# TensorE fillers, a twice-folded state scan and earlier tile evictions in a one-core decoder layer step

**Trace summary.** How to read it: one execution, slowest core, us unless ns; L and a number is a source line. 1 busy time by engine, 2 the same in 40 slices (tenths; PEclk the granted TensorE clock), 3 DMA queues, 4 the chain that set the end, 5 groups by cost and what they waited for, 6 DMA issues and landing times.

```text
span 3243.7 us, 40867 instructions
## 1 busy us (share of the span) xinstructions
PE 3015.3 (93%) x16417; PEld 2296.3 (71%) x16417; DVE 1391.6 (43%) x2253; ACT 886.8 (27%) x1291; POOL 342.2 (11%) x296
## 2 busy tenths in 40 slices
PE   6899999989788889899699999999999999999997
PEld 1566667745565555688588888888888888888876
DVE  2522212257434334576533443334433344433568
ACT  1311111244133224244421222212222122221224
POOL 1100000152012110012110000000000000000110
PEclk9999999879699889899799999999999999999999
DMA  9766666255579999765222222222222222223352
GB/s 337 232 203 200 193 199 161 68 70 172 134 235 340 352 352 365 288 197 176 85 78 89 81 79 89 79 85 85 78 83 81 89 80 85 78 78 111 99 163 89
DMA packets 249905, 497.64 MB, mean 153 GB/s; under 512 B 48707, under 2 KB 59187, under 8 KB 247979
## 3 DMA queue, kind: packets, MB, share of 16 engines
q1 hardware_dynamic: 239188, 456.38, 44.7%
q0 software_dynamic: 10528, 38.64, 4.0%
HBM read 473.54 MB, written 21.37 MB: 153 GB/s over the span
## 4 chain that ended last, share of the span: by engine, by line
PE 54%; DVE 4%; issue 1%; ACT 1%; DMA 0%; DVEq 0%; ACTq 0%; SPq 0%
PE ps L327 8%; PE ps L329 8%; PE ps L328 8%; PE ps L322 7%; PE ps L323 7%; PE ps L324 7%; PE ps L332 4%; PE ps L331 4%; DMA raw<-in_w_down 0%; DVE xlo L2171 0%; DVE yt L2492 0%; DVE yt L2703 0%; DVE yt L2482 0%; DVE yt L2641 0%; DVE yt L2640 0%
## 5 line engine op out<-in xcount | busy, mean ns | idle before, releaser
L294 DVE TENSOR_TENSOR wlo<-raw,whi 128x1024 fp32r<-128x1024 f32 x361 | 452.5, 1255 | 887.3 <-ACT whi L289 887.1
L289 ACT ACTIVATE whi<-raw 128x1024 fp32r<-128x1024 f32 x361 | 380.9, 1056 | 1169.5 <-PE ps L332 1090.9
L322 PE MATMUL ps<-xhi,whi 128*128 128x512 f32 x1408 | 553.7, 393 | 14.4 <-DVE kT L2849 4.5
L324 PE MATMUL ps<-xhi,wlo 128*128 128x512 f32 x1408 | 549.3, 390 | 0.0
L323 PE MATMUL ps<-xlo,whi 128*128 128x512 f32 x1408 | 549.3, 390 | 0.0
L327 PE MATMUL ps<-whi,rhi 128*128 128x512 f32 x960 | 376.1, 392 | 5.0 <-DVE rsm L2627 3.9
L329 PE MATMUL ps<-wlo,rhi 128*128 128x512 f32 x960 | 374.4, 390 | 0.0
L328 PE MATMUL ps<-whi,rlo 128*128 128x512 f32 x960 | 374.3, 390 | 0.0
L322 PEld LDWEIGHTS ps<-xhi,whi 128*128 128x128 f32 x1408 | 265.2, 188 | 86.1 <-issue 27.9
L324 PEld LDWEIGHTS ps<-xhi,wlo 128*128 128x128 f32 x1408 | 265.2, 188 | 55.9
L323 PEld LDWEIGHTS ps<-xlo,whi 128*128 128x128 f32 x1408 | 265.4, 189 | 54.0
(11 more groups left out here) (536 smaller groups left out, 3600.0 us busy)
## 6 DMA issues: line engine op xcount, KB each, us to landing
pg<-in_cache_k SPq DMA_DIRECT2D x128, 512.0 KB, 8.1
pg<-in_cache_v SPq DMA_DIRECT2D x128, 512.0 KB, 5.6
raw<-in_w_up SPq DMA_DIRECT2D x128, 512.0 KB, 3.6
raw<-in_w_down SPq DMA_DIRECT2D x128, 512.0 KB, 3.8
adr<-in_w_ada SPq DMA_DIRECT2D x127, 512.0 KB, 5.9
raw<-in_w_in SPq DMA_DIRECT2D x64, 512.0 KB, 5.4
raw<-in_w_o SPq DMA_DIRECT2D x49, 512.0 KB, 5.0
raw<-in_w_ada SPq DMA_DIRECT2D x33, 512.0 KB, 7.0
```

Source lines behind the costliest of these rows:

```text
L289: nc.scalar.activation(whi[gl % NW][:, :, :], rawt(g)[:, :, :], ACT.Copy).then_inc(S("w_hi"), 1)
L294: nc.vector.tensor_tensor(wlo[gl % NW][:, :, :], rawt(g)[:, :, :], whi[gl % NW][:, :, :].bitcast(F32), ALU.subtract).then_inc(S("w_lo"), 1)
L322: nc.tensor.matmul(acc[:, :], hw[:, k2, n], hi[:, k, :], start=st, stop=False)
L324: mm = nc.tensor.matmul(acc[:, :], lw[:, k2, n], hi[:, k, :], start=False, stop=en)
```

**Timings so far.**

| what | value |
|---|---|
| median of three runs | 3241.93 us |
| profiled execution, its own time | 3245.39 us |
| its span in the trace | 3243.7 us |
| TensorE busy | 3015.3 us (93%) |
| VectorE / ScalarE / GpSimd busy | 1391.6 / 886.8 / 342.2 us |
| mean granted TensorE clock | 0.956 of full |
| last K product and turn of a table, end | about 823.3 us |
| last four modulation products (`adx`) start | 837.97 us |
| first `outputs` product starts | 843.75 us |
| ScalarE's copy into `Hd` | 839.76 us, 3.75 us long |
| ScalarE's modulation copy, VectorE's gate copy at the first chunk's end | end at 196.66 and 197.22 us |
| first Mb read, first wbd read, second run of Mb reads issued | 827.67, 841.51, 852.35 us |
| `z_load(0)` issued | 881.09 us |
| TensorE between 880 and 888 us | busy 2.2 us |

**Reference program.**

```python
proj = h @ w_in                       # 2048 x (3*1024 + 8 + 1024): q, k, v, forget logits, u
q, k, v, f_logit, u = split(proj)
# _s5: per group g (64 groups, 64 states, 16 channels)
bu = einsum('blgc,gpc->blgp', u, bb)  # complex inputs of the state
_, _, h_re, h_im = lax.associative_scan(combine, (lam_re, lam_im, bu_re, bu_im), axis=1)
y = einsum('gcp,blgp->blgc', c_re, h_re) - einsum('gcp,blgp->blgc', c_im, h_im) + d_skip * u
z = gelu(y)
zz = einsum('blgc,gce->blge', z, w_glu) + b_glu
out = zz[..., :16] * sigmoid(zz[..., 16:])
```

**Patch.** Three places differ. In the projection, both copying engines take their two prompt tiles first and the sample rows after. In the state-space stage the folded chunks are folded once more: 16 dependent steps with the 32-step power `L32`, then one unfolding more; the odd chunks are written into `Hd` by the subtraction and addition themselves, and ScalarE copies the even ones. On TensorE, 24 products of 128x512 that nobody reads go between the K tables and the last modulation products, and 16 more after those. The four `adx` loads are issued ahead of the store of `Kst`, into other places, and `wbd` is cleared in two halves, the second after the last modulation product.

```diff
@@ s_sp
             for g in range(GW + 8, GR):
                 adw_load(e, g)
             e.wait_ge(S("k_out"), 16)
+            e.wait_ge(S("s_acc"), NX)
+            e.wait_ge(S("X_im"), NX)
+            e.wait_ge(S("Y_re"), 2)
+            e.wait_ge(S("Y_im"), 2)
+            for g in range(GR, GR + 4):
+                adw_load(e, g)
             e.wait_ge(S("K_ev"), 8)
             e.dma_start(kpad_d.rearrange("(gp r) c w -> (r c) gp w", r=2)[:, :, 112:240], Kst[:, :, :]).then_inc(
                 S("k_out"), 16)
             e.wait_ge(S("ada_used"), NGC * ADA - 4)
-            for g in range(GR, GR + 4):
-                adw_load(e, g)
...
-                    e.wait_ge(S("wbd0"), 1)
+                    e.wait_ge(S("wbd0"), 2)
@@ s_pe
+        def fill_state(where, n):
+            for _ in range(n):
+                nc.tensor.matmul(ps[where][:, :], fillr[:, 0:P], fillr[:, :], start=True, stop=True)
...
-            for g in range(GR + 1, GR + 4):
-                e.wait_ge(S(f"adb_full{g % 3}"), ADB0[g % 3] + 16 * (g // 3) + 16)
+            e.wait_ge(S("S_ev"), NX)
+            e.wait_ge(S("fillr"), 1)
+            fill_state(1, 24)
+            e.wait_ge(S("adx_full"), 64)
             e.wait_ge(S("scan_end"), B("scan_end") + 1)
             for g in range(GR, GR + 4):
                 adw_pe(e, g)
+            fill_state(1, 16)
...
-            e.wait_ge(S("Hd"), 2)
+            e.wait_ge(S("Hd"), 4)
@@ s_dve
-            for j in range(0, NCH, 2):
-                V.tensor_tensor(rt[:, 0], Hst[:, j], l16r, ALU.mult)
-                own(V.tensor_tensor(rt[:, 1], Hst[:, j], l16i, ALU.mult))
-                own(V.tensor_tensor(rt[:, 0], rt[:, 0], Sj[:, j + 1], ALU.add))
...
+            HQ = NCH // 4
+            o1, o3 = (Sj[:, 0:NCH].rearrange("p (a b) i g -> p a b i g", b=4)[:, :, b] for b in (1, 3))
+            tmp = Hst[:, 33:33 + HQ]
+            for i in (0, 1):
+                ins = V.tensor_tensor(tmp[:, :, i], o1[:, :, i], w16r, ALU.mult)
+            own(ins)
+            own(V.tensor_tensor(o3, o3, tmp, ALU.add))
+            for i in (0, 1):
+                ins = V.tensor_tensor(tmp[:, :, i], o1[:, :, 1 - i], w16i, ALU.mult)
+            own(ins)
+            V.tensor_tensor(o3[:, :, 0], o3[:, :, 0], tmp[:, :, 0], ALU.subtract)
+            own(V.tensor_tensor(o3[:, :, 1], o3[:, :, 1], tmp[:, :, 1], ALU.add))
+            for j in range(0, NCH, 4):
+                V.tensor_tensor(rt[:, 0], Hst[:, j], l32r, ALU.mult)
+                own(V.tensor_tensor(rt[:, 1], Hst[:, j], l32i, ALU.mult))
+                own(V.tensor_tensor(rt[:, 0], rt[:, 0], Sj[:, j + 3], ALU.add))
+                V.tensor_tensor(Hst[:, j + 4, 0], rt[:, 0, 0], rt[:, 1, 1], ALU.subtract)
+                own(V.tensor_tensor(Hst[:, j + 4, 1], rt[:, 0, 1], rt[:, 1, 0], ALU.add))
+
+            h4, h2 = (Hst[:, 0:NCH].rearrange("p (a b) i g -> p a b i g", b=4)[:, :, b] for b in (0, 2))
+            V.tensor_tensor(h2[:, :, 0], h4[:, :, 0], w16r, ALU.mult)
+            V.tensor_tensor(o3[:, :, 0], h4[:, :, 1], w16i, ALU.mult)
+            V.tensor_tensor(h2[:, :, 1], h4[:, :, 1], w16r, ALU.mult)
+            own(V.tensor_tensor(o3[:, :, 1], h4[:, :, 0], w16i, ALU.mult))
+            own(V.tensor_tensor(h2, h2, o1, ALU.add))
+            own(V.tensor_tensor(h2[:, :, 1], h2[:, :, 1], o3[:, :, 1], ALU.add))
+            V.tensor_tensor(h2[:, :, 0], h2[:, :, 0], o3[:, :, 0], ALU.subtract).then_inc(S("hst"), 1)
...
-            V.tensor_tensor(ho[:, :, 1], ho[:, :, 1], od[:, :, 1], ALU.add).then_inc(S("hst"), 1)
-            own(V.tensor_tensor(ho[:, :, 0], ho[:, :, 0], od[:, :, 0], ALU.subtract))
-            V.tensor_copy(Hd[:, 0, :, 0:NCH], Hst[:, 0:NCH, 0, :].rearrange("p j g -> p g j")).then_inc(S("Hd"), 1)
+            hodd = Hd[:, :, :, 0:NCH].rearrange("p i g (a b) -> p i b a g", b=2)
+            V.tensor_tensor(hodd[:, 1, 1], ho[:, :, 1], od[:, :, 1], ALU.add).then_inc(S("Hd"), 1)
+            V.tensor_tensor(hodd[:, 0, 1], ho[:, :, 0], od[:, :, 0], ALU.subtract).then_inc(S("Hd"), 1)
@@ s_act
-            nc.scalar.activation(Hd[:, 1, :, 0:NCH], Hst[:, 0:NCH, 1, :].rearrange("p j g -> p g j"),
-                                 ACT.Copy).then_inc(S("Hd"), 1)
+            for i in range(2):
+                nc.scalar.activation(Hd[:, i, :, 0:NCH].rearrange("p g (a b) -> p g a b", b=2)[:, :, :, 0],
+                                     Hst[:, 0:NCH, i, :].rearrange("p (a b) g -> p g a b", b=2)[:, :, :, 0],
+                                     ACT.Copy).then_inc(S("Hd"), 1)
@@ block.scalar, end of a projection chunk
+                    for t in (1, 3):
+                        e.wait_ge(S(f"acc{t}"), c + 1)
+                        evac(c, t, "a", kind, half)
                     e.wait_ge(S("w_used"), NGC * (c + 1))
...
                     nc.scalar.activation(csum[c % 2][:, :], ps[bank(4, c)][64:128, :], ACT.Copy).then_inc(S("half"), 1)
-                    for t in (3, 1):
-                        evac(c, t, "a", kind, half)
@@ block.vector, end of a projection chunk
-                    e.wait_ge(S("half"), c + 1)
-                    nc.vector.tensor_tensor(csum[c % 2][:, :], csum[c % 2][:, :], ps[bank(4, c)][0:64, :],
-                                            ALU.add).then_inc(S("csum"), 1)
...
                     for t in (0, 2):
                         e.wait_ge(S(f"acc{t}"), c + 1)
                         evac(c, t, "v", kind, half)
+                    e.wait_ge(S("half"), c + 1)
+                    nc.vector.tensor_tensor(csum[c % 2][:, :], csum[c % 2][:, :], ps[bank(4, c)][0:64, :],
+                                            ALU.add).then_inc(S("csum"), 1)
```

More of the change, by code:

```diff
@@ L147, in program @@
                   "y_acc2": ("glu", 16), "qz0": ("gain", 1), "qz": ("powers", 1), "draw0": ("bb", 1),
-                  "raw_full3": ("k_out", 32), "raw_full4": ("zg_in", 64), "raw_full5": ("adb_full2", 832),
+                  "raw_full3": ("k_out", 32), "raw_full4": ("zg_in", 64), "raw_full5": ("adb_full2", 816),
                   "p_sum": ("scT", 1), "selj": ("lf_l", 1), "x1_in": ("wf_in", 16), "g2_in": ("gb_in", 48), "fin_q": ("sig", 16),
                   "fin_std": ("s_prm", 1), "fin_m": ("K_ev", 8), "fin_s": ("K_acc", 8), "fin_y": ("m_val", 20),
-                  "fin_z": ("h_T", 1), "feps": ("wf", 1), "prp": ("cc", 2), "hst": ("cc", 4), "scan_end": ("cc", 3)}
+                  "fin_z": ("h_T", 1), "feps": ("wf", 1), "prp": ("cc", 2), "hst": ("cc", 3), "scan_end": ("cc", 4)}
         sems = {}
@@ L949, in program @@
         bbt = at("bbt", [P, GP, GC], W0 + 119296)
-        dd = at("dd", [32, GP, 32], W0 + 115200)
+        dd = at("dd", [32, GP, 32], W0 + 110592)
         expi = at("expi", [P, GP], R0 + 61056, I32)
@@ L985, in program @@
         L16 = at("L16", [P, 2, GP], R0 + 60416)
+        L32 = at("L32", [P, 2, GP], R0 + 60672)
         h0r = at("h0r", [P, 2, 2, P], R0 + 16384)
@@ L994, in program @@
         assert pos[0] + 4096 <= W0
-        adx = [at(f"adx{i}", [P, GK, CW], W0 + 73728 + 4096 * i) for i in range(4)]
+        adx = [at(f"adx{i}", [P, GK, CW], W0 + x) for i, x in enumerate((83968, 88064, 118784, 114688))]
         selj = at("selj", [P, 32], FIN0)
@@ L1016, in adw_load @@
             e.dma_start(adw_buf(g)[:, :, :], ada_src(ORD[ADA1 + g // NGC], g % NGC)).then_inc(
-                S(f"adb_full{g % 3}"), 16)
+                S(f"adb_full{g % 3}") if g < GR else S("adx_full"), 16)
         def adw_pe(e, g):
@@ L1146, in s_sp @@
             e.wait_ge(S("st_out"), 96)
+        fillr = at("fillr", [P, CW], W0 + 73728, F32R)
+        def fill_state(where, n):
+            for _ in range(n):
+                nc.tensor.matmul(ps[where][:, :], fillr[:, 0:P], fillr[:, :], start=True, stop=True)
         def s_pe(e):
@@ L1291, in s_pool @@
             e.wait_ge(S("s_acc"), NX)
-            nc.gpsimd.memset(wbd[:, :, :, :], 0.0).then_inc(S("wbd0"), 1)
+            nc.gpsimd.memset(wbd[:, 0:4, :, :], 0.0).then_inc(S("wbd0"), 1)
             e.wait_ge(S("pageid"), 16)
@@ L1297, in s_pool @@
             e.wait_ge(S("ada_used"), NGC * ADA)
+            nc.gpsimd.memset(wbd[:, 4:8, :, :], 0.0).then_inc(S("wbd0"), 1)
             nc.gpsimd.memset(one[:, :], 1.0).then_inc(S("one"), 1)
@@ L1442, in s_dve @@
             e.wait_ge(S("eye16"), 1)
+            e.wait_ge(S("Kbd"), 1)
             dsh = [32, GP, 32]
@@ L1474, in s_dve @@
             l16r, l16i = (L16[:, i].unsqueeze(1).to_broadcast(sh) for i in (0, 1))
-            for j in range(0, NCH, 2):
-                V.tensor_tensor(rt[:, 0], Hst[:, j], l16r, ALU.mult)
-                own(V.tensor_tensor(rt[:, 1], Hst[:, j], l16i, ALU.mult))
-                own(V.tensor_tensor(rt[:, 0], rt[:, 0], Sj[:, j + 1], ALU.add))
-                V.tensor_tensor(Hst[:, j + 2, 0], rt[:, 0, 0], rt[:, 1, 1], ALU.subtract)
-                own(V.tensor_tensor(Hst[:, j + 2, 1], rt[:, 0, 1], rt[:, 1, 0], ALU.add))
@@ L1482, in s_dve @@
```

(39 more changed lines are left out.)

**Estimate beforehand.** The prediction took TensorE to bound the kernel and summed its standstills and slow stretches: 11 us from the projection plus 15 us from the state-space stage (scan and clock, less queue waits), 26 us, giving 3216 us, between 3208 and 3225 us.

**Outcome.** The kernel now needs 0.62% less time.

The changed kernel took 3221.13 us, the median of five runs (3212.07 to 3228.21), beside 3241.93 us before (five runs, 3237.94 to 3244.21): a ratio of 0.9938, with a 95% interval of 0.992 to 0.9956. That is 0.62% or about 20 us less. The profiled execution is the slowest of the five, 3228.21 us (span 3226.5 us); the fastest had a mean granted clock of 0.964 of full, this one 0.957.

A forecast was written before the change was run, and what follows sets the result against it.

The forecast's parts named there:

- clock term: Outputs(0) to (3): fillers bridge TensorE's standstill from 823.3 us, so 36 us become 22; 14 us saved, about 6 lost queueing.
- Projection, forecast 11 us: Eight chunk ends: copying prompt tiles before sample rows cuts TensorE's waits of 2.2 to 2.8 us each, together 11 us.
- Scan, forecast 7 us: State-space scan: sixteen fewer steps save 15.7 us, folding adds 11, copies leave the path; Hd near 836 instead of 843.5 us.
- the forecast's way to a slower kernel: Before outputs: clock falls before the last fillers, early adx loads delay Kst store and Mb; about 3248 us; slower: 0.02.
- the other half of the forecast step: DMA queue behind outputs: z_load(0) near 866 us, TensorE ready at 860; about 6 us lost waiting for Mb and zg.

**Why the prediction was right, and which term of it was not.**

The kernel became 0.62% faster, 3241.93 to 3221.13 us, where 3216 us (3208 to 3225) was forecast. The time lies in the range, but the sum behind it was 26 us and the gain about 20, and one of its terms did not come. The main cause of the measured outcome is in two parts: the earlier eviction of the prompt tiles in the projection, which alone took the kernel from 3244.2 to 3232.92 us, and the second folding of the scan, whose removal from the kernel without fillers made the stretch ahead of the outputs 4.2 us longer in the trace and the median 4.75 us longer (3223.88 to 3228.63, on two chips). The filler products gave nothing that these runs can show: without them the kernel took 3223.88 us, ratio 0.9944, with them on the same chip 3221.54 us, ratio 0.9945. On that chip the new order alone gave 11.3 us and the rest of the change without the fillers another 9.0 us (3232.92 to 3223.88), of which the folding's 4.2 us are shown and the remainder is not assigned. That the time came so near to the forecast without its clock term is thus in part luck.

**Projection, forecast 11 us: right.** TensorE waited 2.1 to 3.0 us (2.2 to 2.8 in the forecast) at each of eight chunk ends for the copy of tile 0, 19.6 us in all; with the prompt tiles copied first these waits are 1.5 us at four ends, 0.3 us at two, none at one and 1.8 us at the last, 8.3 us in all, so 11.3 us went. The forecast had also seen why four ends keep most of their wait: VectorE first has to copy a gate block that TensorE turns only at the very end of the chunk. The trace shows 14.2 us from the first gate products to prompt attention. Of the 3 us beyond the waits about 2 are clock: at the seventh chunk end the granted clock averaged 0.83 over 10 us before and 1.00 after, which is 3.4 us at half rate and costs 1.7 us. These are windows of the kernel before and then of the changed one, the last columns being the granted clock, DMA share and GB/s:

```profile
570.00:580.00 10.00, 7.91 (x29) 6.14 (x28) 3.32 (x5) 2.62 (x4) 4.10 (x5) 0.83 0.44 107
```

```profile
556.00:566.00 10.00, 10.00 (x45) 8.27 (x45) 3.37 (x5) 3.80 (x5) 0.05 (x1) 1.00 0.29 90
```

Not all of the 14 us reached the end in every execution. The forecast let the later stages move along. The X tables, two stages later, took 41.3 us before, 45.1 us in the profile after and 40.1 us in another execution of the same changed kernel. The X tables could begin 17.9 us earlier than before, but GpSimd's last table, for which ScalarE's first copy of the states waits, ended only 9.4 us earlier (738.82 us instead of 748.18). The difference is first a wait: TensorE stood still for 3.6 us in the second of the three and for 0.8 us in the third, behind ScalarE, which waited for GpSimd's last table. GpSimd had begun its tables 14.9 us after its operation before in the one and 10.5 us in the other, each time right behind VectorE's table of powers. The rest is clock, a mean of 0.96, 0.89 and 0.96. Of the seven profiled executions with the new order, three have a wait of 3.6 or 3.7 us there and four one of at most 0.8 us. What makes VectorE late in those three was not looked into. By the medians the new order alone is worth 11 us.

**Scan, forecast 7 us: right in kind, too large by 3.** The stretch, from the last turn behind the K tables to the first outputs product, fell from 21.5 to 17.3 us. Steps were priced well: 16 fewer at 0.98 us against 11.2 us of folding. What was mis-sized is the tail, from the unfolding of the odd chunks to the last value in Hd. It took 12.0 us before (831.51 to 843.51) and 12.1 us after (812.30 to 824.44), where about 3 us less were expected: the copies into Hd went off the path, but the two operations that now write Hd directly take 2.1 us each instead of 1.2, and a small copy of 512 columns, which had stood ahead of the tail, moved into it and took 1.2 us. With one folding and everything else kept (no fillers) the stretch was 21.05 us, so the folding is what shortened it. With two foldings and the loads for the last modulation products (adx) put back late it was 17.9 us: the early loads, on which the forecast had leaned for its fillers, matter to it by 1 us.

**Clock, forecast 14 us less 6 us lost in the queue: this step failed.** The forecast took the fillers to bridge the standstill, so that outputs(0) to (3) would take 22 us instead of 36. They took 35.6 us in one profiled execution of the changed kernel and 36.8 us in another (818.17 to 854.97). The granted clock was full when they began and fell to its lower level, 1.2 GHz, about 2 us later in the one and 0.5 us in the other. Two standstills were left, 1.9 and 1.3 us in one execution and 2.3 and 2.3 us in the other, since 24 and 16 products are shorter than the waits for the scan and for Hd. The forecast took for granted that the two groups of fillers reach up to what follows them, and did not count the gap that was left right ahead of the outputs. In the first execution the clock even fell once before, at 816.5 us, as in the forecast's way to a slower kernel; the first of the last fillers then ran at half rate, but the clock was back at 820 us and Hd came later than the fillers, so the trace shows no loss from it. That 34 and 30 fillers, with no standstill, brought outputs(0) to (3) down to 20.8 us at the full clock and the kernel to 3214.66 us (3221.54 us with 24 and 16 on the same chip) shows that the outputs can be had at the full clock and that the number of fillers was short. In that kernel the other half of the forecast step showed too: the one DMA queue came to z_load(0) 3.3 us late and the wait for zg, the rows read back for the gates, grew from 5.2 to 8.8 us: 3.6 us, where 6 were forecast. In the kernel as changed this loss did not occur, because TensorE was too slow to meet it.

What makes one fall so dear is that the clock did not come back in the outputs. From 828 to 860 us TensorE was busy without a pause at a granted clock of 0.50; it came back only at about 874.5 us, behind two groups of gates products of 4.2 us each. The Trainium skill, in "TensorE: Matmul & The Clock Gate" under "What's actually happening", says that "the default state is throttled, and activity releases the throttle". The trace agrees for the modulation products and fillers, in which the clock went from 0.51 back to 1.00 at 820 us, and for the gates; it does not bear the sentence out for the outputs, in which the engine was busy for 32 us without a release, though behind the longer fillers they ran at the full clock for all their 20.8 us.

**What stays open.** Longer fillers both closed the gaps and put 24 more products ahead of the outputs; which of the two counts was not taken apart. Not every standstill is followed by a fall: in the second profiled execution the first one, of 2.3 us, was not. And one execution of the changed kernel took 3212.07 us with a mean clock of 0.964. Its outputs may have run at the full clock by chance, but it was not the profiled one, and a kernel without any fillers, that with the late loads, had an execution of 3211.81 us as well; so such times do not need the fillers.

**What to carry to other kernels.**

Fillers paid here only when they reached, without a gap, up to the work that they were to keep fast. Measure the wait that they must cover, and take a few products more than it needs: what they run over (1.4 us here) was less than what the clock gave back (15 us). Price the two sides of a stage apart (the copies that free a bank, the chain of small operations, the clock, the DMA queue behind it) and test them one by one, since here two of the change's parts carried all of the gain that the runs can assign. When one stage is made earlier, look at who else feeds the stages behind it: GpSimd's tables moved by only 9.4 us where TensorE came 17.9 us earlier. Copy out first what the next products need first; the order of evictions was the cheapest part of the change and gave half of the result.

**What the runs showed of the hardware.**

- In outputs(0) to (3) of the changed kernel TensorE was busy for 32 us (828 to 860) at a granted clock of 0.50 and the clock did not rise, while the same products ran for 20.8 us at 1.00 in the kernel with 34 and 30 fillers.
- An addition of 1024 columns per partition took 1.2 us on VectorE with its result in the input's layout and 2.1 us when it wrote with a stride into Hd. In the kernel without fillers and with late loads the same two operations took 1.99 and 2.05 us while ScalarE and GpSimd ran nothing (ScalarE from 811.70 to 820.65 us). The stride, not a neighbour engine, is thus the likely cause, which was not tried by itself.
- What the clock does behind a standstill differs from execution to execution of one kernel: ahead of the last modulation products TensorE stood still for 1.9 us in one profiled execution of the changed kernel, and the clock was at 0.50 by 817 us; it stood still for 2.3 us in the other, and the clock stayed at 1.00.
